# A second load of memory tokens issued one weight tile sooner, in a hybrid encoder step on eight cores

**Trace summary.** One profiled execution on the slowest core, in us unless ns is written; L12 is line 12 of the kernel. 1 busy time (PEld: TensorE's weight loads), 2 busy tenths in 40 slices (PEclk: granted clock), 3 DMA queues, 4 the chain that ended last, 5 costly groups with the idle time before them and its releaser, 6 DMA issues.

```text
span 461.2 us, 8745 instructions; the slowest of 8 cores (445.0 to 461.2 us)
## 1 busy us (share of the span) xinstructions
PE 440.2 (95%) x3082; PEld 394.9 (86%) x3082; DVE 292.1 (63%) x514; ACT 186.8 (40%) x307; POOL 133.4 (29%) x60
## 2 busy tenths in 40 slices
PE   5989999999999999999999999999997999999993
PEld 3989999997999889999999999999996998665672
DVE  3888511344985778777788777788658751365523
ACT  4775312254142444544454543445565200034311
POOL 0000444497232833566433665330000000000000
PEclk9999999999999999999999999999997999999997
DMA  7997222477022632664433244354894899999921
GB/s 206 284 335 237 94 92 93 142 224 228 2 92 89 224 103 100 204 230 161 147 131 103 105 149 137 104 179 120 295 297 181 253 335 339 339 355 315 318 112 29
DMA packets 28556, 86.27 MB, mean 187 GB/s; under 512 B 5348, under 2 KB 8476, under 8 KB 28252
## 3 DMA queue, kind: packets, MB, share of 16 engines
q1 hardware_dynamic: 24692, 83.95, 55.5%
q10 hardware_dynamic: 3816, 1.70, 1.4%
HBM read 82.18 MB, written 4.64 MB: 188 GB/s over the span
## 4 chain that ended last, share of the span: by engine, by line
PE 73%; DVE 10%; DMA 7%; ACT 4%; issue 3%; SPq 1%; DVEq 0%; ACTq 0%
PE ps L729 72%; DMA w_in<-weights 7%; PE ps L732 2%; DVE prompt_sig L1640 1%; ACT prompt_w_hi L1237 1%; DVE prompt_w_lo L1536 1%; ACT prompt_prob L1455 1%; DVE prompt_carry L1717 1%; DVE prompt_sig L1641 1%; DVE prompt_sb_e L1700 1%; DVE prompt_sp_lo L1713 1%; SPq L587 1%; DVE prompt_bias L1824 1%; DVE prompt_yT L1496 1%; DVE prompt_mh_lo L1508 0%
## 5 line engine op out<-in xcount | busy, mean ns | idle before, releaser
L710 POOL TENSOR_TENSOR prompt_w_lo<-w_in,prompt_w_hi 128x1024 fp32r<-128x1024 f32 x56 | 133.2, 2406 | 178.3 <-ACT prompt_w_hi L1237 99.8
L729 PE MATMUL ps<-prompt_h,prompt_w_hi 128*128 128x384 f32 (+1 forms) x448 | 135.5, 376 | 0.0
L1237 ACT ACTIVATE prompt_w_hi<-w_in 128x1024 fp32r<-128x1024 f32 x87 | 90.0, 1051 | 54.3 <-DMA w_in<-weights 54.2
L729 PE MATMUL ps<-prompt_h,prompt_w_lo 128*128 128x192 f32 (+1 forms) x352 | 102.1, 290 | 0.0
L729 PEld LDWEIGHTS ps<-prompt_h,prompt_w_hi 128*128 128x128 f32 x448 | 83.3, 188 | 7.8
L729 PEld LDWEIGHTS ps<-prompt_h,prompt_w_lo 128*128 128x128 f32 x352 | 66.8, 190 | 4.6
L729 PE MATMUL ps<-prompt_w_hi,prompt_h 128*128 128x256 f32 x384 | 68.9, 281 | 0.7 <-DVE prompt_w_lo L1536 0.7
L729 PEld LDWEIGHTS ps<-prompt_w_hi,prompt_h 128*128 128x128 f32 x384 | 59.3, 188 | 1.3 <-issue 1.3
L729 PE MATMUL ps<-prompt_w_lo,prompt_h 128*128 128x256 f32 x192 | 54.1, 282 | 0.0
L1536 DVE TENSOR_TENSOR prompt_w_lo<-w_in,prompt_w_hi 128x1024 fp32r<-128x1024 f32 x31 | 38.2, 1247 | 11.1 <-ACT prompt_w_hi L1237 10.7
L729 PE MATMUL ps<-prompt_u,prompt_w_hi 128*128 128x384 f32 x128 | 37.1, 362 | 0.3 <-DVE prompt_w_lo L1536 0.3
(11 more groups left out here) (194 smaller groups left out, 702.3 us busy)
## 6 DMA issues: line engine op xcount, KB each, us to landing
w_in<-weights SPq DMA_DIRECT2D x87, 512.0 KB, 5.1
prompt_w<-weights SPq DMA_DIRECT2D x26, 1024.0 KB, 19.4
prompt_x_tok<-x SPq DMA_DIRECT2D x4, 512.0 KB, 12.3
bias_full<-bias_rows ACTq DMA_DIRECT2D x12, 96.0 KB
prompt_bias<-bias_full SPq DMA_DIRECT2D x1, 1152.0 KB, 21.7
mem_tok<-mem SPq DMA_DIRECT2D x2, 512.0 KB, 5.9
out_mk<-prompt_mem_kT SPq DMA_DIRECT2D x2, 512.0 KB, 14.0
out_mv<-prompt_mem_v SPq DMA_DIRECT2D x2, 512.0 KB, 14.1
```

The costliest lines, as they stand in the source:

```text
L710: G.tensor_tensor(w_lo[:, s, :, :], w_in[:, s, :, :], w_hi[:, s, :, :].bitcast(F32), ALU.subtract).then_inc(S("w_lo_done"), 1)
L729: return nc.tensor.matmul(out, lhs, rhs, start=start, stop=True, skip_group_check=True)
L1237: A(w_hi[:, w % RING, :, :], w_in[:, w % RING, :, :], ACT.Copy).then_inc(S("w_hi_done"), 1)
```

**Timings so far.**

| | us |
|---|---|
| median of 3 runs | 462.17 (461.69 to 464.72) |
| the profiled execution | 462.77 |
| its span, slowest core (core 4) | 461.2 |
| spans of cores 0 to 7 | 454.9, 460.1, 460.6, 457.9, 461.2, 458.7, 457.8, 445.0 |
| TensorE busy, core 4 | 440.2 (95%) |
| VectorE, ScalarE, GpSimd busy | 292.1 (63%), 186.8 (40%), 133.4 (29%) |

**Reference program.**

```python
for i in range(DEPTH):                                   # DEPTH = 2
    hp = rmsnorm(xp, pre_norm[i])
    mk_p, mv_p = project_mem(mem_prompt, mem_norm[i], w_mem_kv[i])   # rmsnorm(mem, g) @ w: 256 tokens, 4 heads of 128
    # q, k, v, qm, z = split(hp @ w_in)
    # i == 0: stick-breaking attention, 12 heads; i == 1: window attention, 24 heads, sinks and bias
    om_p = mem_attend(qm_p, mk_p, mv_p)
    xp = xp + rmsnorm(gate_out(o_p, om_p, z_p, w_out[i]), post_norm[i])

def gate_out(o, om, z, w):
    return (jnp.concatenate([o, om], axis=-1) * jax.nn.silu(z)) @ w
```

**Patch.** It has five parts. The load of the memory tokens for layer 1 is issued at tile 77 instead of 78 of SyncE's loop on the prompt cores, and in both shapes ahead of the wait for the ring slot instead of behind it. ScalarE rounds tile 79 behind output 5 instead of output 4. VectorE computes two token rests behind output 5's splits and the other six behind output 6's addition, ahead of the split of tile 81; before, it was four behind output 5's splits and four behind the split of tile 81. At the start ScalarE rounds tile 7 ahead of the first token square, and squares the second part ahead of tile 8. In layer 1 of the prompt cores each `gate3` moves behind the next projection's copy and the next transpose's copy.

```diff
@@ Shape, prompt @@
-            self.mem_again = T_OUT0 + 14
+            self.mem_again = T_OUT0 + 13
@@ Shape, both @@
-        self.hi_behind = ((9,), (10,), (11,), (12, 13), (14, 15), (16,), (17, 18), (19,))
+        self.hi_behind = ((9,), (10,), (11,), (12, 13), (14,), (15, 16), (17, 18), (19,))
         self.lo_behind = ((8,), (9,), (10,), (11, 12), (13, 14), (15, 16), (17,), (18,))
-        self.rest_behind = {5: (0, 1, 2, 3), 6: (4, 5, 6, 7)}
@@ layer1_order @@
-    order, scored, last = [], [], len(attention_units(sh)) - 1
+    order, scored, last, held = [], [], len(attention_units(sh)) - 1, None
     for i, x in enumerate(OWN[:-2]):
         order.append(x)
         if i in turns:
             order.append(turns[i])
         if not sh.past:
+            order.append(held)
             order += [("n", u) for u in scored if u != last]
...
-        order.append(gates[2])
+        if sh.past:
+            order.append(gates[2])
+        held = gates[2]
@@ sync @@
+            if w == sh.mem_again:
+                if not sh.past:
+                    sp.wait_ge(S("o_ready"), SBH)
+                sp.dma_start(mt[:, :, :], a["mem"]).then_inc(S("mem_in"), 16)
             use = last_use(w - sh.ring)
             if use[0] == "half":
                 sp.wait_ge(S("half_used"), use[1] + 1)
             else:
                 projected(sp, use)
-            if w == sh.mem_again:
-                if not sh.past:
-                    sp.wait_ge(S("o_ready"), SBH)
-                sp.dma_start(mt[:, :, :], a["mem"]).then_inc(S("mem_in"), 16)
@@ scalar, start @@
         round_x(1)
+        split_hi(7)
         square_x(0)
-        split_hi(7)
         round_x(2)
         round_x(3)
+        square_x(1)
         split_hi(T_V)
         split_hi(T_V + 1)
-        for q in range(1, 4):
+        for q in range(2, 4):
             square_x(q)
@@ vector, outputs of layer 0 @@
+            if m == 6:
+                mem_rest(1, range(2, KT))
             for w in sh.lo_behind[m]:
                 split_lo(T_OUT0 + w)
-            if m in sh.rest_behind:
-                mem_rest(1, sh.rest_behind[m])
+            if m == 5:
+                mem_rest(1, range(2))
```

More of the change, by code:

```diff
@@ L226, in layer1_order @@
             order.append(gates[1])
-        order.append(gates[2])
+        if sh.past:
+            order.append(gates[2])
+        held = gates[2]
+    assert sh.past or held is None
     order += [("v", u) for u, at in enumerate(sh.when["v"]) if at == len(OWN) - 2]
```

**Predicted.** The slowest core sets the time; on core 4 TensorE waits 3.43 us for memory rests, then runs at half clock. Core 3's 457.4 + 1.6 beyond the span + 0.4 for the clock - 0.6 to the median gives 458.8; range 456.2 to 462.3.

**After the run.** The edit hardly moved the run time (-0.48%).

| | before | after |
|---|---|---|
| median of 13 runs | 462.17 | 460.10 |
| the profiled execution | 462.77 | 460.1 |
| its slowest core | core 4, 461.2 | core 4, 458.6 |

The ratio of the times is 0.9952, 95% interval [0.9937, 0.9968]: 2.2 us less, a gain of half a percent that is real but under 1%. I read the cores first. The columns are span and mean granted clock; the rows answer to the earlier trace rows.

What follows compares the result with a forecast made beforehand.

Steps and rivals of the forecast that it cites:

- the 0.4 that I had added for a fallen clock: Term of the sum: one chance in two that the clock falls on a core that counts; core 4 had paid 2.1 us.
- The wait for the rests: TensorE, second memory projection, core 4: waits 3.43 us for the memory's rounding rests, then the lower clock costs 2.1 us.
- Part 1: Memory load right behind tile 76: comes 3.5 us sooner, read no sooner, as tile 77 lands 2.5 us later.
- three units of 1.7: DMA time per tile's worth of data, 1.7 us; the memory counts as two tiles ahead of tile 77.
- Part 2: ScalarE rounds tile 79 behind output 5's copy and square: a new TensorE wait of 1.3 us at tile 79.
- Part 3: VectorE computes six rests ahead of tile 81's split: 3.0 us won there, last value pair 4.5 us sooner on core 4.
- Part 4: Start of the kernel, token squares behind tile roundings: gain 0, with -0.2 to +0.5 on a core without idle time.
- Part 5: Layer 1, gate multiplications behind the next copies out of PSUM: 0.5 us won on every prompt core, bounds 0 and 0.9.
- core 3 at 457.4: Core 3, its tile 76 1.9 us late, gains only the gates' 0.5 from 457.9 and becomes the slowest.
- the gain stays on the wrong cores: Rival: cores gain 0 to 4.5 us by their tile 76, one stays slow; time 461.0, chance 0.22.
- The early load as pure gain: Rival: tile 77 keeps its landing of 330.8, core 4 gains 6.6 us; time 456.5, chance 0.22.
- The ring falling behind: Rival: a tile's worth takes 2.2 us throughout (decides from 2.15), tile 86 late; time 463.3, chance 0.08.

Runs made afterwards that it cites:

- load_alone: Only the memory load's move (issued at tile 77, ahead of the ring wait) on the kernel before: 464.01 us against 462.62, ratio 1.0022.
- tile79_back: The changed kernel with tile 79 rounded behind output 4 again, the load still early: 459.46 us, ratio 0.9929 to the kernel before.
- load10: The changed kernel with tile 79 rounded behind output 4 again and the load issued right behind tile 73: 460.56 us, ratio 0.9947 to the kernel before.

**Why the prediction came out as it did.**

**The total.** Forecast 458.8 with its own bounds of 457.5 to 460.3; measured 460.1, or 459.95 by the ratio. The range held it, and the value was 1.2 us too hopeful. It would have been 1.6 without the 0.4 that I had added for a fallen clock, which did not come in this stretch. That it is so near is in part luck: the time was to be that of core 3, for a reason that did not apply, and core 4, which set it, lies 2.4 us over my value.

**What bounds the kernel** was read rightly. The wait for the rests was the one large stall, and the clock behind it had its price: with the stall gone the granted clock is 1.00 where it was 0.50, and it is 1.00 from 334 to 370 us on all seven prompt cores.

**Part 1, the order of landings: right. The size of the term: wrong.** I set the load at "comes sooner and is read no sooner", worth 0. The mechanism is the one I named, tile 77 behind the load. But I had the tile 5.1 us plus three units of 1.7 behind tile 76's issue, 10.2 us. Tile 76 itself took 6.2 us, and from its landing at 330.4 to that of tile 77 at 336.0 are 5.6 us, 1.87 per unit. The rounding of tile 77 started 11.9 us behind the issue of tile 76 (336.06 - 324.2). Behind the 1.6 us more stand two new waits of TensorE, 1.20 at tile 77 and 0.69 at tile 78, where I had 0.3 in all. `load_alone` prices the step at +0.22% [0.06, 0.38] where I had 0. Of the 1.6, 1.1 is tile 76, for which I had the median of all tiles (5.1), and 0.5 the three units. The bounds (1.46 to 2.2) held the unit; on the seven cores it is 1.66 to 2.06. The wait at tile 78 is 0.69 or 0.70 us on six cores, whether the one at tile 77 is 0.71 to 1.35 us (three cores) or under 0.4 (the others). So its length, as far as the traces tell, is the order's, with four memory roundings between tiles 77 and 78 on ScalarE, and not that of the lateness.

**Part 2: right, with its size.** A new wait of 1.3 us at tile 79 was foretold; it is 1.10 on core 4, and `tile79_back` shows that part 2 makes it.

**Part 3: the cause of the gain, right; its size, too large.** I gave it the gain and named VectorE as next. The scaling waits for nothing, as predicted, and the chain from there to the last value pair is 7.92 us (366.74 - 358.82), where I had 7.94. The pair was to start 4.5 us sooner on core 4 and started 2.0 sooner. Of the 2.5 us missing, 1.1 lie ahead of the stretch: this execution issued tile 76 at 324.2, not 323.08. That is a spread between executions and cores, not an effect (over the seven cores the mean of that issue is 323.3 before and 323.6 after). Counted from the issue of tile 76 the pair came 3.1 us sooner. The rest, 1.4, is about what part 1 was short by (1.6); no run takes it by itself.

**Part 4: right.** Gain 0; alone 1.0010 [0.9998, 1.0021].

**Part 5: nearly its size.** The wait is gone as said, and some 0.4 us of the 0.5 are left at the end.

**The slowest core.** I had core 3 at 457.4, gaining 0 but for the gates, since its tile 76 had been late. It has 458.0; but in this execution its tile 76 came at 329.5, within the 327.7 to 330.4 of the others, so that reason did not apply. It was core 4 that set the time, 2.4 us over my 456.2. Which core is last changes from run to run. By the two profiled executions core 2 won 3.6 us, core 1 3.8, core 3 none, and core 0 lost 2.7, which looks like the rival "the gain stays on the wrong cores". But core 0 had issued tile 76 at 322.0 before and at 324.4 after, so 2.4 of its 2.7 lie ahead of the stretch. Over the executions behind the ratios (11 of the changed kernel, and 58 of the kernel before in the sessions of the experiments) the mean span fell on every prompt core, by 1.0 us (core 4) to 2.9 (core 5), on core 3 by 2.2. A core's gain can't be read from one execution of each kernel, and my values for single cores rested on one.

**The rivals.** The early load as pure gain is refuted by `load_alone`. The ring falling behind did not come: at 1.66 to 2.06 us per unit it stays under my 2.15.

**What to carry to other kernels.**

Price a load that is moved up by the transfers behind it: it is read sooner only if its reader does not stand behind one of them in its own order. When a stall is the distance between two places in engine orders (here two rests behind a split), reordering is the cure and earlier data is not; a kernel with the order alone and one with the load alone tell them apart. And after a stall is gone, follow the next engine's chain to its end before adding gains: here VectorE took back what `load10` had won on TensorE.

**What the runs showed that I had not expected.**

- With the load ahead of it, the 512 KB tile took 9.5 us from issue to landing on core 4 (7.4 to 9.6 on the seven) against a median of 5.1 over all tiles. A second queue did not help it (9.4), and on three cores it made the tile ahead of the load late too (9.4 against 6.2 on core 4).
- The wait for the rests in `load_alone` was 1.99 or 2.00 us on seven cores while the memory took from 6.5 to 10.1 us between issue and landing on them. In the kernel before the same wait was 1.02 to 3.43 us. A wait that repeats to 0.01 us over cores whose transfers differ was here the sign of a stall set by the orders.
- In `load_alone` the granted clock behind that 2.00 us wait fell on some cores and not on others: from 350 to 356 us it was 0.72 on cores 0 and 4, 0.74 on core 5 and 1.00 on the other four. The price can be read from this: from the end of that wait to the last value pair the three cores needed 17.8 to 18.2 us, the four 16.6 to 16.7. The length of the wait alone does not decide: in the kernel before, core 6 waited 1.02 us and has 0.72 from 350 to 356, core 0 waited 1.28 and has 1.00. What decides stays open.
